# Two-layer hybrid block: the last decay-distance tile and the last head's output root move behind copies on ScalarE

### Which function is being tuned?

```python
gc = jnp.cumsum(g, axis=-1)
decay = jnp.exp(jnp.where(tril, gc[..., :, None] - gc[..., None, :], -jnp.inf))
lmat = jnp.where(strict, jnp.einsum('nbhid,nbhjd->nbhij', kb, k) * decay, 0.0)
tmat = lmat + jnp.eye(DN_CHUNK, dtype=F32)
sol = lax.linalg.triangular_solve(tmat, rhs, left_side=True, lower=True, unit_diagonal=True)
attn = jnp.einsum('nbhid,nbhjd->nbhij', q, k) * decay
...
def dn_out(o, z, norm_w, w_out):
    y = rms_norm(o.astype(z.dtype), norm_w) * jax.nn.silu(zh)
    return y.reshape(bn, l, DN_V_W) @ w_out
```

### What does the change do?

In the passes that prepare a next head (0 to 14), the distances of tile 3 move from ahead of the level-3 copies to behind them, between the Exp of tiles 0, 1 and the Exp of tiles 2, 3. In the last pass (15), `output_root` moves from ahead of the level-2 copies to behind them. No instruction is added or left out; only ScalarE's order changes.

```diff
                 rear_split_hi(act, base + (3 if more else 2))
-                if i:
+                if i and more:
                     output_root(i - 1)
                 base_copy(i, 2)
                 if more:
                     rear_split_hi(act, base + 4)
-                    for t in range(NT):
+                    for t in range(NT - 1):
                         decay_distance(n, t)
+                else:
+                    output_root(i - 1)
                 base_copy(i, 3)
                 if more:
-                    decay(n)
+                    decay(n, 0, 2)
+                    decay_distance(n, NT - 1)
+                    decay(n, 2, NT)
                 if not more:
                     rear_split_hi(act, base + 3)
```

### Where does the old version spend its time?

One profiled execution on the slowest core, in us unless ns is written; L12 is line 12 of the kernel. 1 busy time (PEld: TensorE's weight loads), 2 busy tenths in 40 slices (PEclk: granted clock), 3 DMA queues, 4 the chain that ended last, 5 costly groups with the idle time before them and its releaser, 6 DMA issues.

```text
span 2431.8 us, 59202 instructions
## 1 busy us (share of the span) xinstructions
PE 2333.5 (96%) x25854; PEld 1942.7 (80%) x25854; DVE 1097.8 (45%) x2337; ACT 1128.4 (46%) x2042; POOL 1162.6 (48%) x634
## 2 busy tenths in 40 slices
PE   6999999999999978999999999999999999999997
PEld 2576777777778866788888888888888888888997
DVE  3143444333340037555555555555555555553323
ACT  3343333323342247654565456644664466443443
POOL 2232333333335535456644765466545664563554
PEclk9999999999999989999999999999999999999999
DMA  9855555555543221232322332333323322336553
GB/s 375 316 214 197 205 208 211 192 182 192 202 189 123 87 96 59 94 114 105 106 81 106 106 114 74 107 103 114 101 85 113 107 97 89 106 114 224 192 181 116
DMA packets 99347, 352.15 MB, mean 145 GB/s; under 512 B 10768, under 2 KB 15248, under 8 KB 96784
## 3 DMA queue, kind: packets, MB, share of 16 engines
q1 hardware_dynamic: 99088, 348.36, 40.8%
HBM read 336.13 MB, written 12.19 MB: 143 GB/s over the span
## 4 chain that ended last, share of the span: by engine, by line
PE 82%; ACT 8%; DVE 4%; DMA 2%; issue 2%; POOL 1%; SPq 0%; ACTq 0%; DVEq 0%
PE bank L695 8%; PE bank L697 8%; PE bank L696 8%; PE bank L884 7%; PE bank L886 6%; PE bank L885 6%; PE bank L652 3%; ACT scratch L1584 3%; PE bank L1124 2%; PE bank L924 2%; PE bank L925 2%; PE bank L1126 2%; PE bank L1125 2%; PE bank L926 2%; PE bank L1093 2%; PE bank L981 2%
## 5 line engine op out<-in xcount | busy, mean ns | idle before, releaser
L479 POOL TENSOR_TENSOR wl<-raw,wh 128x1024 fp32r<-128x1024 f32 x215 | 517.2, 2412 | 622.1 <-ACT wh L474 622.1
L884 PE MATMUL bank<-hh,wh 128*128 128x512 f32 (+1 forms) x1040 | 406.8, 391 | 21.3 <-DVE hl L1830 14.8
L407 POOL TENSOR_TENSOR wl<-raw,wh 128x1024 fp32r<-128x1024 f32 x85 | 207.6, 2450 | 406.6 <-ACT wh L402 406.4
L886 PE MATMUL bank<-hh,wl 128*128 128x512 f32 (+1 forms) x1040 | 380.0, 365 | 1.3 <-issue 1.3
L885 PE MATMUL bank<-hl,wh 128*128 128x512 f32 (+1 forms) x1040 | 379.5, 365 | 0.0
L474 ACT ACTIVATE wh<-raw 128x1024 fp32r<-128x1024 f32 x232 | 245.5, 1060 | 277.8 <-PE bank L926 121.4
L695 PE MATMUL bank<-hh,wh 128*128 128x512 f32 x864 | 346.0, 401 | 5.9 <-ACT scratch L1511 3.3
L697 PE MATMUL bank<-hh,wl 128*128 128x512 f32 x864 | 338.4, 392 | 0.0
L696 PE MATMUL bank<-hl,wh 128*128 128x512 f32 x864 | 338.1, 391 | 0.0
L884 PEld LDWEIGHTS bank<-hh,wh 128*128 128x128 f32 x1040 | 196.6, 189 | 56.3 <-issue 14.5
L886 PEld LDWEIGHTS bank<-hh,wl 128*128 128x128 f32 x1040 | 196.5, 189 | 35.0 <-issue 1.7
(11 more groups left out here) (299 smaller groups left out, 4528.5 us busy)
## 6 DMA issues: line engine op xcount, KB each, us to landing
raw<-w_in SPq DMA_DIRECT2D x259, 512.0 KB, 3.6
raw<-w_ada SPq DMA_DIRECT2D x101, 512.0 KB, 5.5
raw<-w_out SPq DMA_DIRECT2D x84, 512.0 KB, 3.8
scratch<-w_ada SPq DMA_DIRECT2D x59, 512.0 KB, 6.0
scratch<-keep_g SPq DMA_DIRECT2D x15, 1024.0 KB, 5.8
scratch<-w_in SPq DMA_DIRECT2D x23, 512.0 KB, 6.8
raw<-w_gate SPq DMA_DIRECT2D x22, 512.0 KB, 5.3
scratch<-xT SPq DMA_DIRECT2D x2, 4096.0 KB, 12.9
```

The costliest lines, as they stand in the source:

```text
L407: eng.tensor_tensor(fl[h % SPLIT], ring[ring_slot("half", h)], fh[h % SPLIT].bitcast(F32), ALU.subtract)\
L479: eng.tensor_tensor(buffers(s)[1], raw[:, s % RAW, :], buffers(s)[0].bitcast(F32), ALU.subtract)\
L884: pe.matmul(ps, w[:, k * P:(k + 1) * P], hhv[:, kk, t0:t1], start=first and k == k0, stop=False)
L886: done = pe.matmul(ps, r[:, k * P:(k + 1) * P], hhv[:, kk, t0:t1], start=False, stop=last and k == k1 - 1)
```

### How long did it take before?

| | before |
|---|---|
| time, median of 3 runs | 2435.93 us (2432.92 to 2438.77) |
| profiled execution | 2433.56 us, span 2431.8 us |
| granted TensorE clock, mean | 0.988 |
| TensorE (PE) busy | 2333.5 us, 96% |
| VectorE (DVE) busy | 1097.8 us, 45% |
| ScalarE (ACT) busy | 1128.4 us, 46% |
| GpSimd (POOL) busy | 1162.6 us, 48% |
| chain that ended last | PE 82%, ACT 8%, DVE 4%, DMA 2%, issue 2%, POOL 1% |

### What was expected?

TensorE was taken as the limit, waiting for ScalarE's copies between two levels of the inverse. A gain of 0.24 us a head over 14 or 15 heads, 3.5 us, gave 2432.4 us, with a range of 2428.8 to 2436.2.

### What happened to the run time?

The edit hardly moved the run time (-0.26%).

The changed kernel takes 2426.58 us (median of 6 runs, 2424.95 to 2428.98) beside 2435.11 us (6 runs) for the kernel before: a ratio of 0.9974, 95% interval 0.9963 to 0.9985, so it is 0.15 to 0.37% faster, about 6 us. The two medians lie 8.5 us apart, which is more than the ratio says; it is the ratio that later runs repeat. Two later comparisons of the same two kernels gave 0.9975 (0.9966 to 0.9984; 2426.35 beside 2432.25 us) and 0.9975 (0.9964 to 0.9985; 2426.62 beside 2432.16 us), with medians 5.9 and 5.5 us apart. The profiled span went from 2431.8 to 2423.1 us, again more than the ratio says.

What follows compares the result with a forecast made beforehand.

Steps and rivals of the forecast that it cites:

- TensorE waits for the copies, and the moved tile ends that wait: Ahead of level 4 of the inverse, 14 heads: level-3 copies start earlier, so TensorE's wait of 0.43 us each goes.
- The copy of y stays where it is and caps the gain: Before the next value bank: TensorE still waits for VectorE's subtraction for y, leaving 0.24 us a head of 0.43.
- further waits in the pass would move along: Later in each head: further waits hang on TensorE's own progress and move with it; no separate size given.
- What the second wait costs: At the next value bank: TensorE, there at 1641.81 us, starts only at about 1642.0, waiting for the subtraction for y.
- The hand-over from VectorE to TensorE: From the subtraction's end at 1641.85 us to TensorE's start: about 0.2 us, taken from the hand-over after the first copy.
- Every pass was given the same 0.24 us: Recurrent layer: 0.24 us gained a head over 14 or 15 heads, 3.5 us in all.
- The anchor: Whole kernel: the starting time from which the gain of 3.5 us was taken to forecast 2432.4 us.
- The root of the last pass is worth nothing: Last head: the root slides into 5.68 us of idle ScalarE time ahead of the level-3 copies, gaining nothing.
- A table load at the switch from Exp to the distances and back, the strongest way to the other side: Ahead of the copy of y: 1.28 us load a head, losing about 1 us each, 2451 us; slower overall had chance 0.05.

Runs made afterwards that it cites:

- the three profiles in the old order: Kernel before, profiled twice, and kernel before with only the last pass's root moved; their 13 steps from pass 1 to 14 took 1035.64, 1036.42 and 1035.66 us.
- all five with the distances moved: Three profiles of the changed kernel, one with only the distances moved, one with the copy of y also early; 13 steps 1032.66, 1032.51, 1032.68, 1032.46, 1028.87 us.

### Why the prediction named the mechanism and missed the time

The main cause of the gain of 6 us: TensorE no longer waits 0.43 us a pass, in 14 passes, for ScalarE's copies between levels 3 and 4 of the inverse (0.49 us from start to start), since a quarter of the distances (1.20 us) moved behind those copies. Moving the distances alone gave a ratio of 0.9973 (0.9963 to 0.9983), the same as the whole change (0.9974, 0.9963 to 0.9985).

- **TensorE waits for the copies, and the moved tile ends that wait: right.** The waits for line 1654 in the loop fell from 7.1 us (15 times) to 1.0 us (once, the last pass). From the last product ahead of level 4 to level 4 it was 1638.07 - 1637.26 = 0.81 us and is 1632.84 - 1632.52 = 0.32 us; from level 3 to level 4 the mean of passes 2 to 14 fell from 5.26 to 4.77 us. So 0.49 us a pass was to be had and not 0.43: the 0.43 counts from a modelled end that lies behind the point at which the next matmul can start. The Trainium skill, "Perfetto Trace Analysis", Summary: the profiler window per engine type, says that TensorE's end is an estimate; the trace agrees: the step from start to start shrank by 0.06 us more than the idle time shown. Steps from start to start are the better measure.
- **The copy of y stays where it is and caps the gain: right.** It starts 7.72 us after the first distance in both kernels. The first product of v now starts 0.40 us behind the last of k and not 0.23. With the copy of y put ahead of the Exp as well, that step is 0.22 us, the passes in the middle of the loop go from 79.4 to 79.1 us, and the kernel takes 2421.2 us beside 2426.4. That further waits in the pass would move along held too: from the join of the inverse's blocks to the next level 3 every kernel takes about 67.4 us, moved distances or not.
- **What the second wait costs: near in sum by luck, wrong in its parts.** Forecast was a start 0.19 us late. It cost 0.17 us at the wait itself and about as much again behind it: the 12 products from the wait to the join take 1640.15 - 1637.16 = 2.99 us, and 1645.05 - 1642.24 = 2.81 us in the kernel before, as TensorE's first steps after the wait are longer (0.34 us instead of 0.23 for the first). The hand-over from VectorE to TensorE was overestimated at 0.2 us: the subtraction ended at 1636.36 + 0.75 = 1637.11 and the product started at 1637.16. In this pass 0.49 - 0.17 - 0.18 = 0.14 us is left, but it is at the edge: over passes 2 to 14 the stretch from level 4 to the join grew from 7.02 to 7.28 us in the mean, so 0.49 - 0.26 = 0.23 us is left. The marks of the passes give (1035.91 - 1032.58) / 13 = 0.26 us, with the means of the three profiles in the old order and of the four of the change and the distances alone. Forecast was 0.24, because a gain taken too small, a hand-over taken too large and a slow start that was left out nearly cancelled. For the middle of the loop the forecast of 3.1 us met 3.3.
- **Every pass was given the same 0.24 us: this term failed.** Passes 0 and 1 have no second wait and keep all. Pass 0 has no y to copy: from its level 3 to its level 4 it took 4.96 us in all three profiles of the old order and 4.37 us in all five with the distances moved, 0.59 us less. (What follows in pass 0 scatters by 2 us in the same code, so no more can be read from it.) In pass 1 the subtraction for y is done before TensorE wants it, and level 3 to level 4 fell by 0.49 us. The whole step from pass 0 to pass 1 fell by 1.1 us (80.71 to 79.58, means as above). Some 0.55 us of that is a stretch behind level 4 of pass 1 in which TensorE was idle for no reason that the profiles name: 0.42, 0.69 and 0.98 us in the three profiles in the old order, and 0, 0.27, 0.32 and 0 in the four others. Why it shrank isn't shown. The parts add up to 0.59 + 1.1 + 3.3 = 5.0 us, not 3.5, and 0.55 of them has no known cause. The remaining 1 us to the measured 6 lies within the interval of the ratio (3.6 to 9.0 us).
- **The anchor was high.** The forecast of 2432.4 us was 2435.93, the median of three runs, less 3.5. In 27 and 12 later runs the kernel before took 2432.25 and 2432.16 us in the median, while the change stayed at 2426.58, 2426.35 and 2426.62. By these medians 3.7 us of the 5.8 us between forecast and measurement lie in the start, and the rest in the size of the gain. By the first comparison alone (2435.11 for the kernel before) only 0.8 us would lie in the start and 5.0 in the gain; the ratio, which came out alike in three comparisons, speaks for the former. The range (2428.8 to 2436.2) reached 3.6 us down from the forecast, not enough for both.
- **The root of the last pass is worth nothing: right.** Moved alone, it gave 0.9995 (0.9986 to 1.0003). In the first two profiles the last pass is 3.4 us shorter (75.86 to 72.51), which invites the other reading. The same changed kernel took 75.46 and 75.00 us there in other profiles, and the kernel before once 73.51.
- **A table load at the switch from Exp to the distances and back, the strongest way to the other side: did not come.** Line 1590 has the same two table loads in both kernels, none in passes 1 to 14, and the moved distances start 1.04 us after the two Exp ahead of them started (1633.44 - 1632.40), with no load between:

```profile
L1590 ACT ACTIVATE scratch<-scratch x64: 614/627/633, 950.6 to 2112.1; 128x512 f32<-128x512 f32 x64
L1590 ACT ACT_TABLE_LOAD  x2: 1283/1283/1283, 949.3 to 996.0; - x2
```

The Trainium skill, "ScalarE: Activation LUTs", Table sets: the hidden batching unit, says that cheap functions such as relu and copy are in every set; the trace agrees, with no load (0 of 1.28 us) at 14 such switches.

### What carries over to other kernels?

Where the limiting engine waits for a serial engine, the order of that engine's list is worth as much as its work: ask of every piece whether someone waits for it now. Then follow the same list to the next thing that the limiting engine wants, as the wait comes back there unless it moves forward too: here half of the gain was held back by a copy of 0.67 us that stood behind 3.3 us of work nobody needed yet. When the parts of two profiles are compared, take from repeats which parts hold still, and don't credit a change with what lies in the others.

### What did the runs show of the hardware that was not expected?

- A wait of 0.17 us on TensorE cost 0.35 us: 0.18 us went into a slower start of the products behind it (0.34 us from the first to the second product instead of 0.23, then 0.24, over 12 products 2.99 instead of 2.81 us). In the kernel without the wait these 12 took 1642.65 - 1639.84 = 2.81 us again. In the mean of passes 2 to 14 the wait cost 7.28 - 6.96 = 0.32 us from level 4 to the join, with the 12 products at 2.94 to 2.99 us.
- Three profiles of the same changed kernel have 72.5, 75.5 and 75.0 us in the last pass, and the mark of pass 0 at 1017.9, 1014.1 and 1018.2 us, while their 13 passes of 79.4 us repeat to 0.2 us.
